# Dense blocks of a two-part network: the last two units' row products, reordered by token tile

## The diff under test

The loop of a dense block is one iteration shorter, and its last iteration is written out. The column sums (`mod_columns(3)`, block 5) and the gate rows (`gate_rows`, block 7) now stand ahead of the last unit's `gate_up` and no longer ahead of the last row product. The row products of the last two units, 24 matmuls in eight groups of three, run in a new order: three groups of the unit before the last, then the last unit's two groups of token tile 0, with `y_first` behind them, then the fourth group of the unit before, with its `d_used`, then the last unit's token tile 1.

```diff
-                with pe.Fori(0, nf // 2 - 1) as j:
+                with pe.Fori(0, nf // 2 - 2) as j:
                     for r in (2, 3):
                         gate_up(n0 + r, dyn + j * 2)
                         down(n0 + r - 1, dyn + j * 2, f0 + r - 1, fdyn + j * 2, False, False)
+                n, f = n0 + nf - 2, f0 + nf - 2
+                gate_up(n, dyn)
+                down(n - 1, dyn, f - 1, fdyn, False, False)
                 if n0 == MOD_START[3]:
                     mod_columns(3)
                 if n0 == START[SECOND + 1]:
                     gate_rows(SECOND + 1)
-                down(n0 + nf - 1, dyn, f0 + nf - 1, fdyn, False, True)
+                gate_up(n + 1, dyn)
+
+                def bank(u, t, h, stop):
+                    wh, wl = flat(u, 2)
+                    return mm3(PA[:, 2 * t + h, :], tuple(x[u % 2][:, t * P:(t + 1) * P] for x in (HH, HL)),
+                               (wh[:, h * 512:(h + 1) * 512], wl[:, h * 512:(h + 1) * 512]), False, stop)
+
+                pe.wait_ge(d_lo, n + 1)
+                pe.wait_ge(h_ready, f + 1)
+                bank(n, 0, 0, False)
+                bank(n, 0, 1, False)
+                bank(n, 1, 0, False)
+                pe.wait_ge(d_lo, n + 2)
+                pe.wait_ge(h_ready, f + 2)
+                bank(n + 1, 0, 0, True)
+                bank(n + 1, 0, 1, True).then_inc(y_first, 1)
+                bank(n, 1, 1, False).then_inc(d_used, 1)
+                bank(n + 1, 1, 0, True)
+                bank(n + 1, 1, 1, True).then_inc(d_used, 1)
                 if n0 in MOD_START[0:3]:
                     mod_columns(MOD_START.index(n0))
```

## The program it belongs to

```python
def swiglu(h, w_gate, w_up, w_down):
    return (jax.nn.silu(h @ w_gate) * (h @ w_up)) @ w_down

# first part, dense blocks 0, 2, 3 and 5 of the kernel's list
hdn = swiglu(rms_norm(x, norm_pre[l, 0]), ffn1_w_gate[l], ffn1_w_up[l], ffn1_w_down[l])
x = x + 0.5 * rms_norm(hdn, norm_post[l, 0])
...
# second part, dense block 7
f = _swiglu(h, ffn_w_gate[i], ffn_w_up[i], ffn_w_down[i])
x = _layer_norm(DN_ALPHA * x + (1 + gt_f) * f, ln_ffn_g[layer], ln_ffn_b[layer])
```

## Where the time went without the edit

| what | value |
|---|---|
| time, median of 3 runs | 2783.05 us (2780.97 to 2787.73) |
| the profiled execution's own time, its span | 2783.34 us, 2781.4 us |
| busy: TensorE, VectorE, ScalarE, GpSimd | 94%, 78%, 53%, 34% of the span |
| row product of the last unit, first dense block | 205.81 to 208.61 us: 2.80 us for 12 matmuls, 0.23 us each |
| row product of the unit before it | 203.02 to 205.81 us |
| last write of the last unit's activation (`h_lo`) | 204.93 to 205.35 us |
| row product of the last unit, block 5 | 1082.62 to 1087.9 us, 0.43 us a matmul |
| the unit before, and the last one, block 7 | end at 1510.86 us and 1515.43 us |

### Its profile

One profiled execution on the slowest core, in us unless ns is written; L12 is line 12 of the kernel. 1 busy time (PEld: TensorE's weight loads), 2 busy tenths in 40 slices (PEclk: granted clock), 3 DMA queues, 4 the chain that ended last, 5 costly groups with the idle time before them and its releaser, 6 DMA issues. The chain is left out here.

```text
span 2781.4 us, 47292 instructions
## 1 busy us (share of the span) xinstructions
PE 2607.8 (94%) x17706; PEld 2382.8 (86%) x17706; DVE 2173.7 (78%) x2487; ACT 1481.3 (53%) x1930; POOL 936.9 (34%) x586
## 2 busy tenths in 40 slices
PE   7999889999997998978998977999999999999997
PEld 7998689999996998758998846999999999999986
DVE  5677666766787675986855895898989898989888
ACT  4336443343434334514334514777777777777765
POOL 6980069879789992125900030000000000000000
PEclk9998899999998998999999987999999999999998
DMA  8763267667655654324554413999989999999985
GB/s 300 256 233 129 100 215 253 230 227 256 215 214 212 220 187 140 129 79 171 183 190 147 160 49 153 355 341 335 353 330 354 337 348 341 345 345 344 345 309 215
DMA packets 129208, 670.57 MB, mean 241 GB/s; under 512 B 14672, under 2 KB 14992, under 8 KB 80064
## 3 DMA queue, kind: packets, MB, share of 16 engines
q1 hardware_dynamic: 111024, 604.72, 59.3%
q0 software_dynamic: 18064, 64.21, 6.7%
HBM read 667.82 MB, written 1.05 MB: 240 GB/s over the span
## 5 line engine op out<-in xcount | busy, mean ns | idle before, releaser
L1695 PE MATMUL work<-xT_hi,wh_gu 128*128 128x256 f32 x2088 | 600.1, 287 | 33.1 <-DVE xT_lo L948 12.4
L1696 PE MATMUL work<-xT_lo,wh_gu 128*128 128x256 f32 x2088 | 598.0, 286 | 0.0
L1697 PE MATMUL work<-xT_hi,wl_gu 128*128 128x256 f32 x2088 | 597.1, 286 | 0.0
L1695 PE MATMUL work<-wh_gu,mixT_hi 128*128 128x256 f32 x1792 | 509.3, 284 | 4.3 <-DVE mixT_lo L1408 3.0
L1696 PE MATMUL work<-wl_gu,mixT_hi 128*128 128x256 f32 x1792 | 507.5, 283 | 0.0
L1697 PE MATMUL work<-wh_gu,mixT_lo 128*128 128x256 f32 x1792 | 507.1, 283 | 0.0
L851 DVE TENSOR_TENSOR wl_gu<-raw_gu,wh_gu 128x2048 fp32r<-128x2048 f32 x158 | 389.7, 2466 | 92.3 <-ACT wh_gu L394 91.8
L1695 PEld LDWEIGHTS work<-xT_hi,wh_gu 128*128 128x128 f32 x2088 | 407.6, 195 | 42.8 <-issue 29.6
L1696 PEld LDWEIGHTS work<-xT_lo,wh_gu 128*128 128x128 f32 x2088 | 407.9, 195 | 4.8
L1697 PEld LDWEIGHTS work<-xT_hi,wl_gu 128*128 128x128 f32 x2088 | 407.5, 195 | 0.0
L856 DVE TENSOR_TENSOR wl_d<-raw_d,wh_d 128x1024 fp32r<-128x1024 f32 x157 | 242.2, 1543 | 179.7 <-ACT wh_d L401 179.7
(11 more groups left out here) (431 smaller groups left out, 4798.6 us busy)
## 6 DMA issues: line engine op xcount, KB each, us to landing
raw_gu<-in_w_gu SPq DMA_DIRECT2D x271, 1024.0 KB, 5.3
raw_d<-in_w_d SPq DMA_DIRECT2D x269, 512.0 KB, 5.3
scratch<-in_w_gu SPq DMA_DIRECT2D x112, 1024.0 KB, 7.3
scratch<-in_w_d SPq DMA_DIRECT2D x112, 512.0 KB, 7.9
scratch<-in_w_mod POOLq DMA_DIRECT2D x96, 512.0 KB, 3.6
scratch<-in_s_b POOLq DMA_DIRECT2D x16, 256.0 KB, 2.9
rows<-in_norm_post POOLq DMA_DIRECT2D x6, 512.0 KB, 4.5
rows<-in_ln_g POOLq DMA_DIRECT2D x4, 512.0 KB, 5.6
```

Source lines behind the costliest of these rows:

```text
L1695: pe.matmul(out_, w[0], m[0], start=start, stop=False)
L1696: pe.matmul(out_, w[0], m[1], start=False, stop=False)
L1697: return pe.matmul(out_, w[1], m[0], start=False, stop=stop)
```

## Timing with the edit

Change in run time: +0.44%.

The changed kernel takes 2795.57 us (median of 20 runs) where the kernel before takes 2782.32 (20 runs): a ratio of 1.0044, 95% interval 1.0034 to 1.0054, so 13 us more, 9.5 to 15 by the interval. The profiled execution took 2799.6 us, its span is 2797.7 us.

The account below looks back on a forecast made before the run. The prediction took TensorE to bound the dense block's loop, with its matmuls unchanged, and only the five block ends to move: 3 x 0.6 + 3.4 + 2.2 = 7.4 us more, so 2790 us, range 2783 to 2797.

Parts of the forecast that it names:

- The first tile does not bind: At the dense blocks' ends: VectorE starts `post` after its low part of the next down weights, so `y_first` 0.7 us earlier gains nothing.
- `post` starts about 1.7 us later: End of first dense block: `d_used` 1.4 us later, behind 18 of 24 matmuls, plus a 0.3 us stall, delays `post`.
- The stall of TensorE for the last activation: First dense block: TensorE reaches the last unit's activation at about 205.1 us, ready at 205.35, a wait of 0.3 us.
- The column sums behind the last product hide about 1 us of it: Blocks 0, 2 and 3: sums of 7.64 us after the last product cover part of the delay, leaving 0.6 us each.
- Block 7: 3.4 us: End of block 7: `d_used` moves from 1510.86 to about 1514.3 us, and VectorE runs without a gap into `post`.
- Block 5: 2.2 us: End of block 5: down weights hold VectorE's second tile until 2.4 us after the last matmul, instead of 0.2.
- slow matmuls that move to the last `gate_up`: Block 5: the slow matmuls at its end shift to the last `gate_up` and cost about as much there.
- The sum: 7.4 us, 2790 us: All five dense block ends: 3 x 0.6 + 3.4 + 2.2 us added, for 2790 us.
- The chances: Whole kernel: faster by over 0.3% 0.05, within 0.3% 0.53, slower by over 0.3% 0.42.

## Looking back

### Why the direction was right and two terms were too small

The main cause of the measured 13 us: the new order of the last row products lets go of a weight buffer later, and the work that leads out of a dense block queues behind the refill of that buffer. The `d_used` of the unit before the last comes behind 18 of the last 24 matmuls instead of 12. ScalarE writes the next block's down weights into the buffer after it (1.06 us), VectorE their low part after that (1.23 us), and only then, in its program order, `post`. In the first dense block `post` (VectorE's first work on the finished tiles) started at 208.31 us before and at 209.81 after, 1.86 us later in the course of the block, though its first tile had been finished since about 206.8. The Trainium skill, "PSUM — Partial Sum Buffer", section "Engine vs sequencer instructions", calls the queues of ScalarE, VectorE and GpSimd strict FIFO; the trace agrees: a finished tile waited until the weights in front of it were done. With those weights moved behind the next block's start, and TensorE's order left as changed, the five block ends lost 0.84 us instead of 13.1, and the kernel took 2775.46 us instead of 2795.57. Of these 20 us some 9 are gained in block 4 (the gated convolution), where the kernel before gains about as much by the same move. With the row products alone put back in the old order the kernel took 2787.16 us and the ends lost 4.7. With the new order alone, the column sums and gate rows back behind the last `gate_up`, it took 2794.63 us and the ends lost 10.0.

Point by point:

- **The first tile does not bind, and its earlier end gains nothing.** Right: in blocks 0, 2, 3 and 7 VectorE ran into `post` without a gap from the weights, before and after. It waited for the tile (1.89 us in block 0) only where the weights had been moved away.
- **`post` starts about 1.7 us later in blocks 0, 2 and 3.** Right: 1.86, 1.87 and 1.87 us. The stall of TensorE for the last activation was forecast as 0.3 us; the row products end 0.47 us later.
- **The column sums behind the last product hide about 1 us of it in all three, 0.6 us each.** Failed in two. It took block 0's row, sums of 7.64 us, for all. There 0.91 of the 1.86 us were hidden and the loss was 0.95 us. In the kernel before, the sums took only 5.6 us in blocks 2 and 3: the granted clock stood at 1.00 for the first 3 us of them and at 0.91 and 0.88 on average in the rest, in block 0 at 0.50 from 3 us after their start. So the next block's transposes already waited about 1 us for VectorE there, and the whole 1.87 us came through, twice, 2.5 us more than forecast.
- **Block 7: 3.4 us, VectorE gapless from the weights into `post`.** Right: 3.20 us. With the products in the old order but the gate rows still ahead of the last `gate_up`, 1.80 us stayed, so the moved rows have a share of their own: they used to fill the time between `d_used` and the last product.
- **Block 5: 2.2 us, with slow matmuls that move to the last `gate_up` and cost about as much.** Failed in its second half, and too small: 5.21 us. The slow matmuls cost more: the row products end 1.9 us later. Before, the sums ran 5.65 us at nearly the full clock and the last product paid, 12 matmuls at 0.43 instead of 0.23 us, 2.4 us. After, the sums took 7.3 us (1075.22 to 1082.56), and the whole `gate_up` behind them 8.4 us where 48 matmuls at 0.12 us are 5.8. The rest, about 3.3 us, is `post`, held by the weights, which the forecast had as 2.2 us, and by five small modulation instructions (0.9 us), which it left out: they used to be done while TensorE was still multiplying. Moving the sums back took 3.1 us off this block; moving the weights took 3.3.
- **The sum: 7.4 us, 2790 us.** The ends measured 13.1 us, so the terms of blocks 2, 3 and 5 were mis-sized by 5.5 us together, all to the same side; 2795.57 us lies near the top of the stated 2783 to 2797. The chances leaned to no change beyond 0.3% (0.53 against 0.42 for slower); it was slower by 0.44%.

The granted clock in block 5, by stretches of 5 us of both traces (columns: us, busy time of PE, its weight loads, DVE, ACT and POOL, then PEclk, DMA share, GB/s); first before, then after:

```profile
1075.00:1080.00 5.00, 5.00 (x38) 4.59 (x37) 2.16 (x4) 2.54 (x3) 0.00 (x0) 1.00 0.57 210
1080.00:1085.00 5.00, 5.00 (x28) 4.52 (x28) 0.76 (x5) 0.00 (x0) 0.00 (x0) 0.69 0.33 105
1085.00:1090.00 5.00, 3.09 (x8) 1.88 (x6) 3.03 (x4) 2.03 (x4) 0.00 (x0) 0.63 0.00 0
```

```profile
1077.00:1082.00 5.00, 5.00 (x31) 5.00 (x30) 3.09 (x2) 1.34 (x1) 0.00 (x0) 0.62 0.38 121
1082.00:1087.00 5.00, 5.00 (x25) 5.00 (x25) 0.00 (x0) 0.00 (x0) 0.00 (x0) 0.50 0.50 197
1087.00:1092.00 5.00, 5.00 (x34) 4.82 (x34) 0.39 (x1) 0.39 (x1) 0.00 (x0) 0.85 0.00 0
```

Before, the lower level (0.5, that is 1.2 GHz) covers the last product and about 1 us of TensorE's idle time behind it, where it costs nothing; after, it lies wholly under TensorE's work, sums and `gate_up`.

What stays open: how much TensorE's own order costs. By the medians 5.9 us of the difference remain when both kernels have the weights moved, by the traces of the block ends 2.1 (2.9 in block 5; the others, from -1.6 to 0.8, nearly cancel). The intervals of those two kernels overlap (0.9974 to 1.0, and 0.9954 to 0.998), and part of the 5.9 us goes with the granted clock.

A share of the clock in the 13 us is open too: the changed kernel's runs read 0.957 in the median, those of the kernel before 0.961, and in every kernel the runs at a lower clock are on the whole the longer ones. It is not the whole: at 0.959 the changed kernel took 2794.5 and 2798.4 us and the kernel before 2782.5 to 2785.6, at 0.961 2784.7 and 2785.6 against 2779.0 to 2784.5. That the five ends and the medians both give 13 us is in part luck, as the two executions in which the ends were read lie 16.3 us apart.

### What to carry to other kernels

When the last work of a stage is reordered so that one result is ready earlier, list what that order releases besides: a buffer let go later is refilled later, and an engine that runs its queue in order does the refill ahead of the waiting result. Put a refill that is not needed soon behind the work that leads out of the stage; here that alone brought the kernel before from 2781.83 to 2769.56 us, though in its trace only 1.3 us of it came at the ends themselves. And read what hides a delay in every block by its own row, as the same instructions took 7.64 us in one block and 5.60 in another.

### What was not expected of the hardware

In block 5 of the changed kernel TensorE's granted clock fell to the half within forty-eight one-column matmuls, although the profile shows TensorE busy throughout (5.00 of 5.00 us), and the 256-column matmuls behind them ran 0.21 us apart instead of 0.12 until it rose again.

Both kernels with the weights moved also gained some 5 us early in block 4, where nothing of the change lies. In the kernel before, some of VectorE's steps there are stretched; first the kernel before, then the same with the weights moved (its L1173 and L860 are L1166 and L856):

```profile
780.25 2.58 DVE L1166 SCALAR_TENSOR_TENSOR scratch<-scratch,cols 128x256 f32<-128x256 f32 x1
...
788.31 3.42 DVE L856 TENSOR_TENSOR wl_d<-raw_d,wh_d 128x1024 fp32r<-128x1024 f32 x1
```

```profile
780.82 0.48 DVE L1173 SCALAR_TENSOR_TENSOR scratch<-scratch,cols 128x256 f32<-128x256 f32 x1
...
787.27 1.21 DVE L860 TENSOR_TENSOR wl_d<-raw_d,wh_d 128x1024 fp32r<-128x1024 f32 x1
```

The Trainium skill, "SBUF — State Buffer", section "SBUF: two separate sides", says that VectorE and GpSimd share one pair of ports as an exclusive lock, held for a whole instruction, which a VectorE instruction with two SBUF inputs needs against a GpSimd instruction that reads SBUF. The trace agrees in part. The two long instructions, 2.58 and 3.42 us, stand beside a GpSimd TENSOR_TENSOR (780.15 for 2.40 us, 786.69 for 3.96). The two short ones of the same shapes, 0.48 and 1.21 us, also stand beside a busy GpSimd, but one in a TENSOR_SCALAR (779.51 for 2.85 us, 786.06 for 5.05). So the moved weights shifted which instructions meet; that this is what makes the 5 us is not shown, as no run here took GpSimd's work away.
